# Two reorderings in a fused transformer kernel: GpSimd's rotary part behind the convolution, ScalarE's exponentials ahead of five slots' casts

**Profile.** How to read it: one execution, slowest core, us unless ns; L and a number is a source line. 1 busy time by engine, 2 the same in 40 slices (tenths; PEclk the granted TensorE clock), 3 DMA queues, 4 the chain that set the end, 5 groups by cost and what they waited for, 6 DMA issues and landing times.

```text
span 3840.8 us, 48358 instructions
## 1 busy us (share of the span) xinstructions
PE 3749.1 (98%) x20274; PEld 3156.3 (82%) x20274; DVE 2368.0 (62%) x3143; ACT 1568.5 (41%) x1551; POOL 106.9 (3%) x151
## 2 busy tenths in 40 slices
PE   8999999999999999999999999999999999999998
PEld 6777777777777778878888899999998888888886
DVE  3456644436555667665755569777556665667777
ACT  3334534434444531145543343345533333333333
POOL 0000000000000000010000000000000000000000
PEclk8999999999999999999999999999999999999999
DMA  5545565644565557643456535556666666666664
GB/s 208 199 171 200 201 233 190 245 169 175 213 226 216 210 183 278 237 157 132 138 212 253 197 143 183 190 214 229 227 236 226 226 224 227 223 239 240 238 245 172
DMA packets 118858, 799.36 MB, mean 208 GB/s; under 512 B 13264, under 2 KB 13648, under 8 KB 31120
## 3 DMA queue, kind: packets, MB, share of 16 engines
q1 hardware_dynamic: 96992, 692.73, 50.1%
q0 software_dynamic: 19376, 82.96, 5.8%
q10 hardware_dynamic: 2304, 20.97, 1.3%
HBM read 752.57 MB, written 44.04 MB: 207 GB/s over the span
## 4 chain that ended last, share of the span: by engine, by line
PE 87%; DVE 7%; DMA 3%; ACT 2%; issue 0%; SPq 0%; DVEq 0%
PE ps L298 24%; PE ps L299 23%; PE ps L300 23%; PE ps L1744 5%; DMA ring<-in_stream_dram 3%; PE ps L1746 2%; DVE ring_r L312 2%; PE ps L1696 1%; PE ps L347 1%; DVE ring_r L2437 1%; ACT high L1823 1%; PE ps L1216 1%; PE ps L1080 1%; PE ps L1555 1%; DVE z L3314 0%; DVE act L2423 0%
## 5 line engine op out<-in xcount | busy, mean ns | idle before, releaser
L306 ACT CAST high<-ring 128x2048 fp32r<-128x2048 f32 x384 | 734.1, 1912 | 1210.9 <-DMA ring<-in_stream_dram 1205.3
L312 DVE TENSOR_TENSOR ring_r<-ring,high 128x2048 fp32r<-128x2048 f32 x384 | 878.8, 2290 | 548.0 <-ACT high L306 545.7
L300 PE MATMUL ps<-high,act_r 128*128 128x512 f32 x1952 | 766.5, 393 | 0.0
L298 PE MATMUL ps<-high,h_r 128*128 128x512 f32 x1600 | 649.5, 406 | 32.4 <-DVE ring_r L2437 21.1
L298 PE MATMUL ps<-high,z_r 128*128 128x512 f32 x1728 | 679.7, 393 | 1.1 <-DVE z L3432 0.8
L299 PE MATMUL ps<-ring_r,z_r 128*128 128x512 f32 x1728 | 676.2, 391 | 0.0
L299 PE MATMUL ps<-ring_r,h_r 128*128 128x512 f32 x1600 | 628.7, 393 | 0.0
L2437 DVE TENSOR_TENSOR ring_r<-ring,high 128x2048 fp32r<-128x2048 f32 x176 | 401.9, 2288 | 293.4 <-ACT high L1823 291.6
L300 PE MATMUL ps<-high,z_r 128*128 128x512 f32 x1376 | 535.9, 389 | 0.0
L1823 ACT CAST high<-ring 128x2048 fp32r<-128x2048 f32 x176 | 335.9, 1911 | 489.6 <-DMA ring<-in_stream_dram 488.9
L299 PE MATMUL ps<-act_r,high 128*128 128x256 f32 x1664 | 470.6, 283 | 0.0
(11 more groups left out here) (496 smaller groups left out, 4041.3 us busy)
## 6 DMA issues: line engine op xcount, KB each, us to landing
ring<-in_stream_dram SPq DMA_DIRECT2D x656, 1024.0 KB, 4.8
hidden<-z POOLq DMA_DIRECT2D x32, 512.0 KB, 6.3
gate_matrix<-z ACTq DMA_DIRECT2D x8, 2048.0 KB, 7.0
r<-gate_matrix POOLq DMA_DIRECT2D x32, 512.0 KB, 6.4
z<-hidden POOLq DMA_DIRECT2D x32, 512.0 KB, 6.8
r<-in_w_ple_dram POOLq DMA_DIRECT2D x2, 2048.0 KB, 9.7
merge_gates<-r ACTq DMA_DIRECT2D x8, 512.0 KB, 4.7
r<-merge_gates POOLq DMA_DIRECT2D x4, 1024.0 KB, 5.3
```

Source lines behind the costliest of these rows:

```text
L298: pe.matmul(out, lhs[0], rhs[0], start=start, stop=False)
L300: return pe.matmul(out, lhs[1], rhs[0], start=False, stop=stop)
L306: sc.copy(high[:, j, :], ring[:, j, :]).then_inc(piece_high[j], 1)
L312: dve.tensor_tensor(ring_r[:, j, :], ring[:, j, :], high[:, j, :], ALU.subtract).then_inc(piece_low[j], 1)
```

**Timings so far.**

| what | value |
|---|---|
| median of 3 runs | 3839.2 us |
| the profiled execution, its own time | 3842.42 us |
| its span | 3840.8 us |
| TensorE busy | 3749.1 us, 98% of the span |
| VectorE busy | 2368.0 us, 62% |
| ScalarE busy | 1568.5 us, 41% |
| GpSimd busy | 106.9 us, 3% |
| mean granted TensorE clock | 0.99 |
| share of TensorE in the chain that ended last | 87% |
| share of VectorE, DMA, ScalarE in it | 7%, 3%, 2% |

**Reference program.**

```python
def diff_mixer(q, k, v, pos, lam, lam_init, subln_g):      # the third mixer, 5 heads, in both layers
    ...
    a1 = masked_softmax(jnp.einsum('bqhd,bkhd->bhqk', qb[..., 0, :], k1) * scale, mask)
    a2 = masked_softmax(jnp.einsum('bqhd,bkhd->bhqk', qb[..., 1, :], k2) * scale, mask)
    pr = (a1 - lam * a2).astype(v.dtype)
    ...

def _retention_inputs(q, k, v, row, col):
    ...
        qh = _rotary_2d(qh, row, col)                      # GpSimd in this kernel
        kh = _rotary_2d(kh, row, col)
    ...

def _mlstm_inputs(q, k, v, gates, conv_w, gate_bias):
    qk = jax.nn.silu(_dwconv_centred(jnp.concatenate([q, k], axis=-1), conv_w))   # three taps, VectorE
    ...
```

**Change tried.** ScalarE's exponentials of the third mixer (slots 39 to 43, in both layers) come ahead of the cast of the same slot's piece. GpSimd waits for the convolution's end and issues the load of `dist` before the rotary part, and no longer behind it. VectorE's evacuation `out_m(0, 0)` comes ahead of two small operations on `modc`.

```diff
+        EXP_FIRST = [q0 + 3 for q0 in SCORES_AT["C"]]
...
                 elif name == "scan":
                     pool.wait_ge(evac[1], EVAC0["rgmo"])
                     pool.wait_ge(consts_p, 16 * 6)
+                    pool.wait_ge(conv_done, 1)
+                    pool.dma_start(dist.rearrange("p d i n -> p (d i n)"), t["dist"]).then_inc(aux, 16)
                     for c0 in (RQ, RK):
                         rope(pool, heads_of(c0, R_HEADS, R_DK, 0, 32), heads_of(c0, R_HEADS, R_DK, 32, 64), R_HEADS, 32,
                              lambda i, w: act[:, RT0 + i * 512:][:, 0:w], who="pool")
                     pool.drain().then_inc(rope_done, 1)
-                    pool.wait_ge(conv_done, 1)
-                    pool.dma_start(dist.rearrange("p d i n -> p (d i n)"), t["dist"]).then_inc(aux, 16)
...
                         for q in range(SLOTS):
-                            if l or q >= 3:
+                            if (l or q >= 3) and q not in EXP_FIRST:
                                 split(l, q)
                             if l:
                                 side(l - 1, q + SLOTS)
                             side(l, q)
+                            if q in EXP_FIRST:
+                                split(l, q)
...
                         dve.tensor_tensor(adac[:, c0:c0 + 24, 0], ps[:, 7, 0:24], adac[:, c0:c0 + 24, 1], ALU.add).then_inc(ada_done, 1)
+                        out_m(0, 0)
                         dve.wait_ge(ada_done, ADA_L + 1)
                         chain(dve, "dve", dve.tensor_scalar(modc[:, 2, :], adac[:, SC2:SC2 + KT, 0], 1.0, None, ALU.add))
                         dve.tensor_tensor(modc[:, 2, :], modc[:, 2, :], cols[:, C_N2:C_N2 + KT], ALU.mult)
-                        out_m(0, 0)
```

**Predicted.** The prediction took TensorE to bound the kernel, so only its gaps count. Its terms, 7.3 + 0.6 + 5.5 = 13.4 us off 3839.2 us, gave 3825.8 us, between 3818 and 3835 us.

**Effect.** The kernel needs nearly the same time, 0.36% less.

The changed kernel took 3827.18 us, the median of 17 runs (3818.01 to 3837.25), beside 3840.22 us for the kernel before (17 runs, 3836.81 to 3846.64). The ratio is 0.9964, with a 95% interval of 0.9955 to 0.9973: 13.8 us less, between 10 and 17. The forecast was 3825.8 us.

What follows compares the result with a forecast made beforehand.

Steps and rivals of the forecast that it cites:

- the first term: Third mixer, both layers: TensorE's waits for VectorE's logits of the second head go, 7.3 us less.
- the third: Scan: convolution without GpSimd beside it saves 9.8 us, the later rotary part gives back 4.3 us, 5.5 us net.
- My mechanism: Third mixer: exponentials ahead of the cast run while the piece is on its way, so both logits waits go, 7.3 us.
- The same price: Scan: after the 8.32 us gap TensorE runs at a clock of 0.50 for some 3 us, about 1.5 us more.
- The other side: Casts of slots 39 to 43 1.8 us late, TensorE waits in ten slots, rotary wait eats its gain: about 3850 us.
- the first half of my reasoning: Scan: GpSimd's rotary operations and the convolution hold each other up; without GpSimd beside it, TensorE's 9.8 us loss goes.
- the 9.8 us that I had: Scan: TensorE's 8.32 us idle behind the convolution plus about 1.5 us of low clock, all expected to go.
- I take 4.3 us given back, 5.5 us net: Scan: loss to the later rotary part, by TensorE's wait for rotated heads or stretched subtractions, set against the 9.8 us.
- 17 us and an unstated rest: Scan: the moved rotary part needs 12 times 1.4 us, 17 us, and more beside three subtractions.
- the far end of the times that I had allowed: Scan: the rotary part, starting at about 1695, ends at about 1712 to 1717.
- my 1 to 6 us: Scan: TensorE wants the rotated heads at about 1711 and waits there 1 to 6 us, or loses it to stretched subtractions.
- the small reordering: Evacuation moved ahead: takes perhaps 0.6 us off TensorE's 1.9 us wait for it.

**Why the prediction was right in its total and wrong in its parts.**

I forecast 3825.8 us from three parts: 7.3 us from the third mixer, 0.6 us from a reordered evacuation, and 5.5 us net from the scan. The kernel took 3827.18 us, 13.8 us less by the ratio of 0.9964. The total was met, but by luck in part: the first term was too small and the third too large, and the two errors made up for each other.

**The main cause is ScalarE's exponentials ahead of the cast, and their term was too small.** ScalarE used to wait for its piece from the stream before it did the first head's exponentials. VectorE's logits of the second head hang on them, and TensorE hung on the logits, 3.69 and 3.62 us in the two layers. With the exponentials ahead of the cast, the first head's run in the time in which ScalarE waits for its piece anyway. With only the exponentials moved the kernel took 3832.54 us beside 3842.97 us, a ratio of 0.9966 (0.9954 to 0.9979), as much as the whole change. My mechanism was right: both waits went. What I priced was only the waits, 7.3 us. In three traces with the old order (the kernel before, one with only the rotary part moved, and one with it left out) six such waits of about 3.6 us show, and behind five of the six TensorE ran at a lowered clock while it was busy, down to 0.50. In layer 1 that was about 2.8 us by an estimate from the clock, and a stretch around the wait took 77.26, 77.15 and 76.05 us in the three traces with the old order and 70.8 to 70.9 us in three with the new: 5 to 6.5 us, not 3.6. In layer 0 such a stretch took 95.47, 99.68 and 97.27 us with the old order, and 92.38, 91.71 and 92.16 us with the new. Both layers together come to about 10 us in two of the old-order traces and 14 us in the third, in which a later wait of 2.10 us and another fall of the clock came on top. I put nothing on the clock in either layer; in layer 0 of the one trace that I had read it happened to stay at 1.00. The same price I did put on the scan's gap.

**The other side did not come about.** I named casts that come late by 1.8 us in ten slots and make TensorE wait. No trace with the new order has a wait of TensorE for the pieces of those slots. In slot 39 of layer 0 the exponentials go into ScalarE's idle time: it waited another 5.60 us for its piece after them. The casts of the next four slots did come late, and by more than I said, 4.4 to 8.4 us measured against TensorE's own progress. So what saved those was not idle time of ScalarE but the slack between a cast and TensorE's need for it.

**The scan gave far less than 5.5 us.** This part moves GpSimd's rotary operations from beside the convolution to behind it, and the first half of my reasoning was right. GpSimd's rotary operations stretched the convolution's blocks from 0.41 us to 1.42 us, and with the rotary part left out TensorE's gap of 8.3 us and the low clock behind it were gone, 10.2 us by the trace against the 9.8 us that I had. The step that failed is "I take 4.3 us given back, 5.5 us net", the price of a rotary part that starts late. Behind the convolution the rotary part runs beside the next subtractions, and four of its operations took 2.32 to 3.35 us instead of 1.27: 7.3 us more, and the whole took 22.4 us where I had counted 17 us and an unstated rest. It ended at the far end of the times that I had allowed. TensorE waited 6.5 us for the rotated heads, just beyond my 1 to 6 us, from which I had taken 4.3, and ran at a clock of 0.50 to 0.62 for 5.8 us after it, about 2.5 us more, which I had left out. Some 9.1 of the 10.2 us were given back, and 1.1 us stayed (1.8 us with this part alone). By the times, this part alone did nothing that can be measured: 3844.19 us beside 3842.97, a ratio of 1.0004 (0.9993 to 1.0016). With the four subtractions beside the rotary part taken off VectorE, all 12 operations took 1.30 us and TensorE did not wait for them. So the move of the rotary part did not take the contention away, it moved it from one two-input operation of VectorE to another.

The Trainium skill has this in "SBUF — State Buffer", section "Who interferes with whom": a VectorE instruction with two inputs in SBUF contends with a GpSimd instruction that reads SBUF. By that rule, the subtraction is as much a partner in contention as the convolution's tap, and the traces agree: 1.27 us became 3.33 us beside a subtraction of 2.29 us. The same page says, in its section "SBUF: two separate sides", that whichever starts first holds the shared ports for its whole instruction and the other fully blocks. The convolution agrees only in part: a block of 0.41 us and a rotary operation of 1.29 us took 1.42 us together in step, less than their sum of 1.70 us, so some of an operation's time overlaps.

**The evacuation.** For the small reordering ahead of two operations on `modc` I had 0.6 us; its wait fell by 0.4 us (1.94 to 1.52), to 1.5 us in both traces with the reordering against 1.9 us in the four without.

**Chance.** The two traces differ by 22.8 us, of which 7.4 us lie in the first 100 us, where the programs are the same: at 30 to 40 us the clock was 0.50 in one execution and 1.00 in the other. Had I explained the whole of the pair's difference, I should have explained an accident. The 1.4 us behind the scan and the 1.6 us between layer 0's mixers and the second input product are not traced further. The stages that are traced sum to 11.1 us (3.1, 6.5, 1.1 and 0.4), inside the 10 to 17 us of the ratio.

**What to carry to other kernels.**

Price a wait of TensorE by its length and by the clock behind it, and look at the other occurrences of the same wait before taking the clock of one: in layer 1 that made 3.6 us into 5 to 6.5 us. Before moving a GpSimd operation away from one VectorE operation, look at what VectorE does at the new place: it is the two-input operations on SBUF that counted here, and the subtractions behind the convolution cost nearly as much as the convolution had. Work that an engine does behind a wait for the stream, but that doesn't need the piece, belongs ahead of that wait, if the casts that then come later still come in time.

**What the runs showed of the hardware.**

- GpSimd and VectorE stretch each other unequally. Beside GpSimd's rotary operations a tap of the convolution took 1.42 us instead of 0.41, and GpSimd's operation 1.42 us on average instead of 1.29. Beside a subtraction of 2.29 us GpSimd's operation took 3.33 us instead of 1.27, and three of the subtractions 2.85 to 3.38 us.
- Waits of TensorE of only 3.6 to 3.7 us were followed by a clock of 0.50, which is 1.2 GHz, in five cases of six, and by 1.00 in the sixth. At the same place of layer 0 the 3 us behind the wait showed 0.66 and 0.67 in two executions and 1.00 in the third. The Trainium skill, in "TensorE: Matmul & The Clock Gate", section "What's actually happening", says that an idle TensorE is taken to half its rate and that where the transition falls varies; the traces agree on both.
- Of six executions, of kernels whose TensorE does the same work up to there, three had a clock of 0.50 to 0.57 at 30 to 40 us and three 1.00. Between two of them that was worth 7.4 us. That is more than half of what this change gained, and it is why single traces can't be subtracted.
